# The modulation product in two rounded passes: split weights, stacked condition columns

## The edit

Layer 0's last 8 slabs and all 12 of layer 1 (160 steps) are now multiplied in rounded form. ScalarE rounds a quarter of a slab (two steps, 128 x 1024 numbers), VectorE (in the attentions) or GpSimd (in the matrix memory) subtracts to get the remainder, and TensorE makes two rounded products per step, one with the high and one with the low part. The condition columns are stacked: rounded columns and their remainders stand side by side as four stationary columns, so that each product gives four rows per slab; a small 0/1 matrix adds the pairs when the rows are turned, and once more for the copy that is stored. Part 0 keeps its plain float32 product, with a count of columns that is doubled. The fills are re-dealt: 48 quarters (96 steps) go into the attentions, 3 quarters for 2 units, the run of 24 steps alone goes away, and 32 quarters (64 steps) go into the matrix memory, one after each of its 32 steps. The turns of layer 0's and of a third of layer 1's modulation move ahead of the memory.

```diff
-        pad = arena[0:56, 23000:23127]
+        csil_parts = area(23108, KT, 60, rounded=True)
+        csil = csil_parts.bitcast(F32)
+        silu = stat[:, 96:112].rearrange("p (v k) -> p k v", v=2)
+        pad = arena[0:56, 9000:9127]
         nab = area(18448, 2, 4, 8, 64)
...
-
-
-        ADA_PARTS = ((0, 0, 4, 64), (0, 4, 8, 32), (1, 0, 12, 0))
-        ADA_BANK = (2, 6, 0)
+            nc.scalar.copy(csil_parts[:, :, 28:30], silu).then_inc(*up(act, "silu high"))
+
+        def silu_low_dve(dve):
+            stage(dve, "setup")
+            dve.wait_ge(*when("silu high"))
+            nc.vector.tensor_tensor(csil_parts[:, :, 30:32], silu, csil[:, :, 28:30], ALU.subtract)\
+                .then_inc(*up(dve, "silu c"))
+
+
+        ADA_PARTS = ((0, 0, 4, 0), (0, 4, 8, 32), (1, 0, 4, 0), (1, 4, 8, 64))
+        ADA_BANK = (2, 6, 7, 0)
+        ADA_FIRST = (None, 0, 32, 48)
+
+        def ada_slab(g):
+            return ("ada0", 4 + g // 4, 0) if g < 32 else ("ada1", g // 4 - 8, 0)
+
+        def ada_quarter(view, g):
+            return view(ada_slab(g))[:, 2 * (g % 4):2 * (g % 4) + 2, :]
+
+        def ada_high_at(g):
+            return area(1024 * (g % 4) if g < 48 else (16400, 20496)[g % 2], 2, 512, rounded=True)
+
+        def ada_high_act(act, g):
+
+            held = stages[act.name]
+            stage(act, "ada_split")
+            act.wait_ge(*when(("slab", slab_at[ada_slab(g)])))
+            if g < 4:
+                act.wait_ge(*when(("qk", "turned", 7)))
+            elif g < 48:
+                act.wait_ge(*when(("ada quarter", g - 4)))
+            elif g < 50:
+                act.wait_ge(*when("gate columns full"))
+            else:
+                act.wait_ge(*when(("ada quarter", g - 2)))
+            nc.scalar.copy(ada_high_at(g), ada_quarter(raw_view, g)).then_inc(*up(act, ("ada high", g)))
+            stage(act, held)
+
+        def ada_low_dve(dve, g):
+            held = stages[dve.name]
+            stage(dve, "ada_split")
+            dve.wait_ge(*when(("ada high", g)))
+            nc.vector.tensor_tensor(ada_quarter(low_view, g), ada_quarter(raw_view, g),
+                                    ada_high_at(g).bitcast(F32), ALU.subtract).then_inc(*up(dve, ("ada low", g)))
+            stage(dve, held)
+
+        def ada_low_pool(pool, g):
+            held = stages[pool.name]
+            stage(pool, "ada_split")
+            pool.wait_ge(*when(("ada high", g)))
+            nc.gpsimd.tensor_tensor(ada_quarter(low_view, g), ada_quarter(raw_view, g),
+                                    ada_high_at(g).bitcast(F32), ALU.subtract).then_inc(*up(pool, ("ada low", g)))
+            stage(pool, held)
+
+        def ada_ahead(u):
+
+            return range(min(48, 3 * u // 2 + 4), min(48, 3 * (u + 1) // 2 + 4))
+
+        def ada_each(u):
+            return 3 * (u + 1) // 2 - 3 * u // 2
 
         def ada_matmuls(pe, part):
             layer, n0, ns, base = ADA_PARTS[part]
-            rows = psum[0:2 * ns, ADA_BANK[part], :]
+            rows = psum[0:4 * ns, ADA_BANK[part], :]
             stage(pe, "ada")
             pe.wait_ge(*bank(ADA_BANK[part], ("ada", part)))
             pe.wait_ge(*when("silu c"))
             pe.wait_ge(*when(("dma", f"ada_b {part}")))
             pe.wait_ge(*when(("dma", "const")))
-            at = slice(base, base + 2 * ns)
+            at = slice(base, base + 4 * ns)
             nc.tensor.matmul(rows, ident[at, at], adab[at, :], start=True, stop=False)
             for i in range(ns):
                 name = (f"ada{layer}", n0 + i, 0)
-                for k in range(KT):
+                live = slice(28 - 4 * i, 28 - 4 * i + 4 * ns)
+                for q in range(4):
                     stage(pe, "ada")
-                    s = slab(pe, name)
-                    ins = nc.tensor.matmul(rows, csil[:, k, 22 - 2 * i:22 - 2 * i + 2 * ns], s[:, k, :],
-                                           start=False, stop=(i == ns - 1 and k == KT - 1))
-                    if k == KT - 1:
-                        event = ("ada", "full", part) if i == ns - 1 else None
-                        ins.then_inc(*up(pe, event))
-                        now[("used", slab_at[name])] = (f"ada_by_{pe.name}", count[f"ada_by_{pe.name}"])
+                    last = i == ns - 1 and q == 3
+                    if part == 0:
+                        s = slab(pe, name)
+                        for k in (2 * q, 2 * q + 1):
+                            ins = nc.tensor.matmul(rows, csil[:, k, live], s[:, k, :], start=False, stop=last and k == 7)
+                    else:
+                        g = ADA_FIRST[part] + 4 * i + q
+                        pe.wait_ge(*when(("ada low", g)))
+                        high, low = ada_high_at(g), ada_quarter(low_view, g)
+                        for j in range(2):
+                            for w in (high, low):
+                                ins = nc.tensor.matmul(rows, csil_parts[:, 2 * q + j, live], w[:, j, :], start=False,
+                                                       stop=last and j == 1 and w is low)
+                    if part or q == 3:
+                        ins.then_inc(*up(pe, ("ada", "full", part) if last else None))
+                        here = (f"ada_by_{pe.name}", count[f"ada_by_{pe.name}"])
+                        if part:
+                            now[("ada quarter", g)] = here
+                        if q == 3:
+                            now[("used", slab_at[name])] = here
                     yield
...
-            nc.scalar.copy(adab[base:base + 2 * ns, :], psum[0:2 * ns, ADA_BANK[part], :])\
+            nc.scalar.copy(adab[base:base + 4 * ns, :], psum[0:4 * ns, ADA_BANK[part], :])\
                 .then_inc(*up(act, ("read", ("ada", part))))
             also(("ada", "rows", part), ("read", ("ada", part)))
 
         def ada_turn_pe(pe, part, b):
             stage(pe, "ada")
             layer, n0, ns, base = ADA_PARTS[part]
-            at = slice(base, base + 2 * ns)
+            at = slice(base, base + 4 * ns)
             pe.wait_ge(*when(("ada", "rows", part)))
             pe.wait_ge(*bank(b, ("mod", part)))
             for j in range(4):
-                ins = nc.tensor.transpose(psum[:, b, 2 * ns * j:2 * ns * j + 2 * ns], adab[at, P * j:P * j + P], ident[at, at])
+                ins = nc.tensor.matmul(psum[:, b, 2 * ns * j:2 * ns * j + 2 * ns], adab[at, P * j:P * j + P],
+                                       cst("pairsum")[at, 0:2 * ns], start=True, stop=True)
             ins.then_inc(*up(pe, ("mod", "turned", part)))
+
+        def ada_sum_pe(pe, part, b):
+
+            stage(pe, "ada")
+            layer, n0, ns, base = ADA_PARTS[part]
+            at = slice(base, base + 4 * ns)
+            pe.wait_ge(*bank(b, ("sum", part)))
+            nc.tensor.matmul(psum[0:2 * ns, b, :], cst("pairsum")[at, 0:2 * ns], adab[at, :], start=True, stop=True)\
+                .then_inc(*up(pe, ("sum", "full", part)))
+
+        def ada_sum_act(act, part, b):
+            stage(act, "ada")
+            layer, n0, ns, base = ADA_PARTS[part]
+            act.wait_ge(*when(("sum", "full", part)))
+            nc.scalar.copy(adab[base:base + 2 * ns, :], psum[0:2 * ns, b, :]).then_inc(*up(act, ("read", ("sum", part))))
+            also(("ada", "sums", part), ("read", ("sum", part)))
...
                     stage(dve, "att")
+                if step is normalise and split is not None:
+                    for g in split(i):
+                        ada_low_dve(dve, g)
...
+                if split == 0 and i < 4:
+                    ada_high_act(act, i)
...
+                if split is not None:
+                    for g in ada_ahead(split + i):
+                        ada_high_act(act, g)
...
                 ins.then_inc(*up(pe, ("ml", "S full", h)))
-                fill(pe, queue, 2)
                 for z in range(2):
...
                         nc.tensor.matmul(psum[:, b, 129:258], qbT[:, h, s], mlC[:, z, :], start=True, stop=True).then_inc(*up(pe, ("ml", "P full", i, z)))
-                        fill(pe, queue, 2)
+                        fill(pe, queue, 1)
...
+                for g in range(48 + 8 * h, 56 + 8 * h):
+                    ada_high_act(act, g)
+                    if g in (75, 77):
+                        ab_out_high_act(act, 0, g // 77)
+                        stage(act, "ml")
...
                         pool.wait_ge(*latest(pool))
+                for g in range(48 + 8 * h, 56 + 8 * h):
+                    ada_low_pool(pool, g)
...
-            ada = [ada_matmuls(pe, part) for part in range(3)]
-            fill(pe, ada[0], 16)
+            ada = [ada_matmuls(pe, part) for part in range(4)]
+            fill(pe, ada[0], 8)
             first_turn_pe(pe, "L0a")
-            fill(pe, ada[0], 8)
+            fill(pe, ada[0], 4)
             first_turn_pe(pe, "C0a")
-            fill(pe, ada[0], 8)
+            fill(pe, ada[0], 4)
             fill(pe, ada[0], 1)
```

(95 more changed lines are left out.)

## What the kernel has to compute

```python
def modulate(x, shift, scale):
    return rms_norm(x) * (1.0 + scale) + shift

def adaln(cond, w, b):
    return jnp.split(jax.nn.silu(cond) @ w + b, 6, axis=-1)
...
# cond: c (1 x 1024) and c_ctx (1024); ada_w: 2 layers x 1024 x 6144
```

## The kernel as it stood

| what | value |
|---|---|
| median of 3 runs | 3209.94 us (3209.03 to 3211.54) |
| profiled execution | 3208.53 us, span 3206.7 us |
| TensorE (PE) busy | 3001.3 us, 94% of the span |
| VectorE (DVE) busy | 1740.6 us, 54% |
| ScalarE (ACT) busy | 1084.0 us, 34% |
| GpSimd (POOL) busy | 315.8 us, 10% |
| modulation product, L812 | 185.9 us busy, 384 records |
| mean granted TensorE clock | 0.962 |

### One profiled run, no edit

How to read it: one execution, slowest core, us unless ns; L and a number is a source line. 1 busy time by engine, 2 the same in 40 slices (tenths; PEclk the granted TensorE clock), 3 DMA queues, 4 the chain that set the end, 5 groups by cost and what they waited for, 6 DMA issues and landing times. The chain is left out here.

```text
span 3206.7 us, 55619 instructions
## 1 busy us (share of the span) xinstructions
PE 3001.3 (94%) x24656; PEld 2366.2 (74%) x24656; DVE 1740.6 (54%) x2730; ACT 1084.0 (34%) x1704; POOL 315.8 (10%) x421
## 2 busy tenths in 40 slices
PE   7999988999998978898989999999899999998999
PEld 3864335899985458888949989865699898455898
DVE  3334367656554057878735555445655554565553
ACT  2233302334331234344223343423443333143432
POOL 2320011000000032323210000000000000200000
PEclk9999999999999989999989999999899999999999
DMA  8323534355553010000044555543245555413353
GB/s 260 100 105 105 184 131 140 124 184 185 193 176 119 26 28 3 3 3 3 19 143 158 191 164 181 185 147 131 80 158 178 176 185 172 151 60 131 101 183 138
DMA packets 250489, 409.30 MB, mean 128 GB/s; under 512 B 10455, under 2 KB 103016, under 8 KB 250120
## 3 DMA queue, kind: packets, MB, share of 16 engines
q1 hardware_dynamic: 245128, 390.39, 35.8%
q0 software_dynamic: 5120, 15.35, 1.9%
HBM read 400.67 MB, written 2.95 MB: 126 GB/s over the span
## 5 line engine op out<-in xcount | busy, mean ns | idle before, releaser
L350 DVE TENSOR_TENSOR ring_parts<-ring,arena_parts 128x2048 fp32r<-128x2048 f32 (+1 forms) x262 | 580.2, 2255 | 276.9 <-ACT arena_parts L343 274.4
L343 ACT CAST arena_parts<-ring 128x2048 fp32r<-128x2048 f32 (+1 forms) x262 | 480.5, 1885 | 521.7 <-PE psum L2701 229.5
L2701 PE MATMUL psum<-arena_parts 128*128 128x256 f32 x2816 | 513.4, 285 | 2.1 <-DVE arena_parts L575 1.7
L2701 PEld LDWEIGHTS psum<-arena_parts 128*128 128x128 f32 x2816 | 444.6, 194 | 3.5 <-DVE arena_parts L575 2.8
L2701 PE MATMUL psum<-arena_parts,ring_parts 128*128 128x256 f32 x1408 | 401.2, 285 | 0.0
L387 PE MATMUL psum<-arena_parts 128*128 128x512 f32 x1024 | 327.1, 393 | 2.0 <-DVE arena_parts L575 2.0
L2701 PEld LDWEIGHTS psum<-arena_parts,ring_parts 128*128 128x128 f32 x1408 | 273.3, 194 | 0.0
L1737 PE MATMUL psum<-arena_parts 128*128 128x512 f32 x768 | 236.8, 389 | 0.0
L387 PEld LDWEIGHTS psum<-arena_parts 128*128 128x128 f32 x1024 | 193.9, 190 | 42.9 <-DVE arena_parts L575 2.7
L387 PE MATMUL psum<-ring_parts,arena_parts 128*128 128x512 f32 x560 | 219.6, 392 | 0.0
L1719 PE MATMUL psum<-arena_parts 128*128 128x256 f32 x1024 | 195.6, 294 | 5.3 <-issue 3.2
(11 more groups left out here) (466 smaller groups left out, 5596.3 us busy)
## 6 DMA issues: line engine op xcount, KB each, us to landing
ring<-in_mlp_w SPq DMA_DIRECT2D x48, 2048.0 KB, 8.3
ring<-in_ada_w SPq DMA_DIRECT2D x24, 2048.0 KB, 7.9
ring<-in_ffn_pre_w_gu SPq DMA_DIRECT2D x44, 1024.0 KB, 6.9
ring<-in_ffn_post_w_gu SPq DMA_DIRECT2D x44, 1024.0 KB, 7.0
ring<-in_ffn_pre_w_down SPq DMA_DIRECT2D x8, 2048.0 KB, 7.8
ring<-in_xmem_wkv SPq DMA_DIRECT2D x8, 2048.0 KB, 7.9
ring<-in_ffn_post_w_down SPq DMA_DIRECT2D x8, 2048.0 KB, 7.9
ring<-in_ab_w_in SPq DMA_DIRECT2D x7, 2048.0 KB, 7.7
```

What stands on the lines that cost most here:

```text
L343: nc.scalar.copy(high_view(name)[:, k, :], raw_view(name)[:, k, :]).then_inc(*up(act, ("high", name, h)))
L350: nc.vector.tensor_tensor(low_view(name)[:, k, :], raw_view(name)[:, k, :], high_view(name).bitcast(F32)[:, k, :], ALU.subtract)\
L2701: ins = nc.tensor.matmul(psum[:, b, 256 * j:256 * j + 256], s[:, k, at:at + P], x_parts[q][:, k, :], start=(k == 0 and i == 0), stop=(k == ...
```

## A guess before measuring

The prediction took TensorE to set the pace where the change acts. Its terms, 22 + 7 + 20 - 3 = 46 us of gain, led to 3164 us, range 3138 to 3192.

## Measured

Run time went up by 0.64%.

The changed kernel took 3228.86 us (median of 4 runs, 3227.2 to 3236.09) against 3209.49 us for the kernel before beside it: a ratio of the means of 1.0064, with a 95% interval of 1.0052 to 1.0076. The forecast was 3164 us.

The account below looks back on a forecast made before the run.

Parts of the forecast that it names:

- The memory: Matrix memory, lasting about 129 us: product shrinks from about 65 to 29 us, then VectorE and GpSimd bind; 20 us gain.
- strongest way to a slower kernel: Matrix memory: GpSimd's remainders take 4 us or more and delay VectorE, some 50 us a head, about 3235 us; slower 0.08.
- The run of 24 steps: Between attentions and decay stage: 24 lone steps at 0.907 us move into the attentions, 22 us saved nearly whole.
- The attentions: Attentions: 64 slow steps (58 us) become 96 fast ones (44 us); with VectorE close to full, 7 us gain counted.
- TensorE's saving: All 160 changed steps: two rounded passes cost 0.46 us instead of 0.907, 72 us less TensorE work, not all reaching the end.
- The extra turns and sums: Added row sums and turns of the stacked condition columns: a cost of about 3 us.

## Afterwards

### Why the prediction was wrong

**The main cause.** The changed kernel is slower because GpSimd's 32 remainders in the matrix memory make VectorE's serial steps stand. With these remainders left out (TensorE multiplying by the rounded part twice, its work unchanged) the kernel took 3200.79 us instead of 3228.86 us: 28.1 us. With 32 subtractions of the same size on other data, which no product waited for, it took 3230.39 us. In the changed kernel VectorE's operation on one number per partition took 791 ns instead of 160, one with two SBUF operands 1059 instead of 352, and one with an operand in PSUM kept its 294 ns. The three lines that grew add 33.9 us, and the memory's stretch (first product of the matrix memory to first turn of the merge behind it) is 144.0 us with GpSimd's remainders and 111.4 us without. In the two lines with two SBUF operands 26 operations were stretched, to as much as 2.25 us, and every one ended within 0.16 us of a remainder's end. The Trainium skill, "SBUF — State Buffer", section "SBUF: two separate sides", says that VectorE and GpSimd share a pair of ports as an exclusive lock held for a whole instruction, which a VectorE operation with two SBUF inputs needs while GpSimd reads SBUF. The trace agrees, by those 26 ends.

A second loss, 16.4 us, lies in the context attention (below). Either one taken out alone brings the kernel back to about the time before or under it (3200.79 us with the memory's remainders left out, 3212.48 us with the context attention's remainders one unit later, 3210.85 us before).

**The memory: 20 us of gain forecast, 8.9 us of loss (135.1 us before, 144.0 after).** The prediction added VectorE's work (87 us) and GpSimd's (about 99 us) as two chains side by side. The price of a remainder was right (2470 ns against 2529 forecast). The step that failed is taking the two engines as independent. The prediction did name this mechanism as its strongest way to a slower kernel, but with remainders of 4 us or more and a memory that follows GpSimd at 50 us a head, and gave slower a chance of 0.08. What came was another course of it: remainders of 2.47 us, 36 us a head, and VectorE's stalls as the price.

**The run of 24 steps: 22 us forecast as saved nearly whole, nothing measured.** These are the modulation steps that ran alone on TensorE between the attentions and the decay stage, the short stage ahead of the memory. The kernel before with 21 of these steps left out took 3210.87 us against 3210.85 us. The step that failed is reading TensorE's 20.8 busy us as time on the path. Beside them ran the decay stage's chain: VectorE's short serial steps from 366 to 383 us, then ScalarE to 387.6 us, and TensorE had to wait 4.4 us for it even so. In the changed kernel it waits 15.3 us.

**The attentions: 7 us of gain forecast; the decay stage started 5.1 us later (392.7 against 387.6 us).** The prediction looked at the load of each engine (VectorE close to full, ScalarE's casts fit) and not at the order. In the context attention VectorE's remainder needed the cast that ScalarE made in the same unit, ScalarE's next exponential needed the maximum that VectorE made after that remainder, and each waited for the other: 22.1 us and 27.5 us in all. Ahead of the context attention the changed kernel was not behind: its first maximum there came at 298.3 us, against 305.0 us before. From the first maximum to the last it then took 61.9 us, against 45.9 us before. With the same remainders taken one unit later it took 41.4 us from the first to the last. The kernel took 3212.48 us, 16.4 us less, and the decay stage began at 376.2 us, 11.4 us ahead of the kernel before. That is more than the 7 us forecast for the attentions, and less than the 29 us forecast for them and the run of 24 steps together. The step that failed is taking engines whose loads fit as engines that do not wait for each other.

**TensorE's saving: 72 us of work forecast, 56 us measured.** The 160 changed steps took 155.6 us of busy time before and 99.4 us after, 0.62 us a step instead of 0.46. Where the granted clock was full, rounded products did follow each other at 0.23 us; at a granted clock of 0.50, the level of 1.2 GHz, they came every 0.42 to 0.43 us (345.0 to 348.0 us in the trace), and the mean granted clock from 200 to 560 us fell from 0.93 to 0.83. This term was too large, but in the changed kernel's memory TensorE was busy for only 23 to 31 us of every 40, so it is not what turned the sign.

**The extra turns and sums: 3 us forecast.** From the merge to the end of the output product the changed kernel took 2.1 us more. That stretch holds the later turns and sums alone, and no run left them out, so the term was not measured by itself.

**The sum.** With the context attention's remainders one unit later and the memory's left out the kernel took 3180.06 us against 3210.17 us. The decay stage then begins 12.0 us earlier than before and the memory is 24.2 us shorter; the last records of the output product start 33 us earlier (546.3 against 579.6 us), and 30 us of these reach the end. The two losses add up to 44.5 of the 48.8 us by which this kernel is faster than the changed one. It leaves out the memory's low parts, so the 30 us are no gain that a complete kernel has shown. The forecast's 46 us less the 22 us that were never on the path would have been 24 us.

**The lower clock does not account for the loss.** Granted clock in the memory's windows fell from 0.93 to 0.96 before to 0.77 to 0.84 after, but with the memory's remainders left out it was 0.74 to 0.87 and the stretch 32.6 us shorter. What the lower clock adds to both was not separated. The stage starts also drift: with the same code up to there the decay stage began at 392.7, 395.6 and 399.7 us in three traces, so a few us of any one start mean little.

**Left open.** The profiled spans differ by 21.6 us, of which 16.6 us arise by the end of the output product at about 596 us. The other 5 us accrue later, where the program is the same, and no run was made on them: the first long product behind (from 602.7 us) starts 16.5 us later than before, and later products 17.5 us later near 2000 us and 22.9 us near 3010 us; with both losses out 3 to 4 us are lost there too. That correct remainders can be had in the memory without the loss (on another engine, or at another place) was not tried.

### What to carry to other kernels

Work handed to an idle GpSimd isn't free when VectorE beside it runs a chain of short operations on SBUF (here it cost 28 us): look for a VectorE operation whose mean time rose while its shape stayed the same. Before a busy stretch of TensorE is counted as saved, ask which chain runs beside it and when that ends. When two engines pass pieces to each other in program order, check that the consumer takes what was made a turn earlier; loads that fit say nothing about it.

### What the runs showed that was not expected

The length of VectorE's operation made no difference when it stood: one number per partition took as long as 128 (up to 2196 and 2250 ns). Which operation stands differed between two runs with the same count and size of subtractions. With the subtractions on other data the operation with one SBUF tensor and a per-partition scalar went from 286 to 1035 ns, and the two-operand one only to 601; in the changed kernel it was 437 and 1059. Why an operation that reads one tensor stands too was not tested. The sum over the three lines was about the same, 39.0 and 33.9 us of growth.
